# The last 14 weight pieces of a two-layer trunk come as row halves with a bounded number in flight

### Which function is being tuned?

```python
def reference(x, w_in, w_o, attn_sink, rel_bias, pool_w, pool_scale, norm_mix, norm_ffn,
              w_gate, w_up, w_down, norm_final):
    bias = _band_bias(rel_bias)
    nq = N_Q_HEADS * HEAD_DIM
    nkv = N_KV_HEADS * HEAD_DIM
    for l in range(DEPTH):
        h = _rmsnorm(x, norm_mix[l])
        z = h @ w_in[l]
        q = z[..., :nq]
        k = z[..., nq:nq + nkv]
        v = z[..., nq + nkv:nq + 2 * nkv]
        p = z[..., nq + 2 * nkv:]
        a = _window_sink_attention(q, k, v, attn_sink[l], bias)
        m = _multiscale_pool(p, pool_w[l], pool_scale[l])
        x = x + jnp.concatenate([a, m], axis=-1) @ w_o[l]
        h = _rmsnorm(x, norm_ffn[l])
        x = x + (jax.nn.silu(h @ w_gate[l]) * (h @ w_up[l])) @ w_down[l]
    return _rmsnorm(x, norm_final)
```

### What was edited?

Pieces 70 to 81 (`PACED` to `LAST - 2`) come as two transfers of 64 rows each with a semaphore for each half; before a half is issued, SyncE waits until the half three places ahead of it has landed. Pieces 82 and 83 keep their column parts (2 and 4) and take the same rule by half pieces; pieces 80 and 81 lose their column parts. `arrived` waits for both row halves. Beside this TensorE's stream has fewer instructions: waits on conditions that an earlier wait covers are left out, `keep_warm` does one matmul of 512 columns behind four of the last pieces in place of two of 256 behind eight, and the final gain is spread by 4 transposes in place of 8 matmuls, for which VectorE writes it in another layout.

```diff
LATE_ORDER = (1, 5, 2, 6, 3, 7, 0, 4, 8, 9)
 LAST = L * NP - 1
-PARTS = {LAST - 3: 2, LAST - 2: 2, LAST - 1: 2, LAST: 4}
+PARTS = {LAST - 1: 2, LAST: 4}
+
+
+PACED = LAST - 13
...
-        final_wide = work[:, 6 * P:6 * P + BANK].rearrange("p (k t) -> p k t", k=KT)
+        final_wide = work[:, 6 * P:6 * P + BANK].rearrange("p (k n) -> p k n", n=P)
         final_gain = work[:, 3 * BANK:4 * BANK]
...
         part_loaded = {n: [sem(f"part_loaded{n}_{i}") for i in range(1, PARTS[n])] for n in PARTS}
+        upper_loaded = {n: sem(f"upper_loaded{n}") for n in range(PACED, LAST - 1)}
         hi_ready = sem("hi_ready")
...
                 sources += [w_gu[l, i] for i in range(N_GU)] + [w_dn[l, i] for i in range(N_DN)]
+
+            def half_landed(n, half):
+                if half and n in upper_loaded:
+                    sp.wait_ge(upper_loaded[n], 16)
+                elif half and n in part_loaded:
+                    sp.wait_ge(part_loaded[n][parts(n) // 2 - 1], 16)
+                else:
+                    sp.wait_ge(loaded[buffer_of(n)], landed(n))
+
             sp.dma_start(x_home[:, :], xT_in).then_inc(xT_loaded, 16)
...
                     sp.wait_ge(piece_done, n - RING + 1)
-                for part, signal in zip(piece_parts(n), [loaded[buffer_of(n)]] + part_loaded.get(n, [])):
-                    sp.dma_start(piece(n)[:, part], source[:, part]).then_inc(signal, 16)
+                if n < PACED:
+                    sp.dma_start(piece(n), source).then_inc(loaded[buffer_of(n)], 16)
+                elif n < LAST - 1:
+                    half_landed(n - 2, 1)
+                    sp.dma_start(piece(n)[0:CH, :], source[0:CH, :]).then_inc(loaded[buffer_of(n)], 16)
+                    half_landed(n - 1, 0)
+                    sp.dma_start(piece(n)[CH:P, :], source[CH:P, :]).then_inc(upper_loaded[n], 16)
+                else:
+                    for i, (part, signal) in enumerate(zip(piece_parts(n), [loaded[buffer_of(n)]] + part_loaded[n])):
+                        if i < parts(n) // 2:
+                            half_landed(n - 2, 1)
+                        else:
+                            half_landed(n - 1, 0)
+                        sp.dma_start(piece(n)[:, part], source[:, part]).then_inc(signal, 16)
             sp.wait_ge(y_first_ready, 1)
...
             v.reciprocal(rstd[:, 3:4], rms[:, 3:4]).then_inc(rstd_ready, 1)
-            v.tensor_copy(final_wide, cols[:, C_FINAL:C_FINAL + KT].unsqueeze(2).to_broadcast([P, KT, CH])).then_inc(final_wide_ready, 1)
+            v.tensor_copy(final_wide.rearrange("p k (h t) -> p k h t", h=2),
+                          cols[:, C_FINAL:C_FINAL + KT].rearrange("p (h k) -> p k h", h=2).unsqueeze(3).to_broadcast([P, KT // 2, 2, CH])).then_inc(final_wide_ready, 1)
             v.wait_ge(rstd_ready, 4)
...
                     pe.wait_ge(loaded[buffer_of(n)], landed(n))
+                    if n in upper_loaded:
+                        pe.wait_ge(upper_loaded[n], 16)
             def turn_x(e):
                 for h in range(2):
             def project_first(n, into, older, k0, k1, width):
-                pe.wait_ge(xg_ready, (k1 - 1) // (KT // 2) + 1)
                 arrived(n)
...
             def project_own(n, into, k0):
-                pe.wait_ge(xg_ready, 7 if n >= NP + GU0 else 6)
                 arrived(n)
...
                 pe.wait_ge(hi_ready, split_count(n))
-                pe.wait_ge(x_hi_ready, k0 // (KT // 2) + 1)
+                if n < GU0 + 2:
+                    pe.wait_ge(x_hi_ready, n - GU0 + 1)
                 products(x_hi, w_hi, start=True)
...
                 products(x_hi, w_lo)
-                pe.wait_ge(x_split, k0 // (KT // 2) + 1)
+                if n < GU0 + 2:
+                    pe.wait_ge(x_split, n - GU0 + 1)
                 products(x_lo, w_hi, stop=True).then_inc(piece_done, 1)
...
                 mm.then_inc(piece_done, 1)
-            def keep_warm(products):
-
-                for _ in range(products):
-                    pe.matmul(b[7][:, 0:HALF], ident, pool_rows[:, 0:NG, :], start=True, stop=True)
+            def keep_warm():
+
+                pe.matmul(b[7], ident, pool_mat[:, :, :, :].rearrange("p g w q -> p (g w q)"), start=True, stop=True)
             pe.wait_ge(rel_ready, 1)
...
             mm.then_inc(bias_gathered, 1)
+            pe.wait_ge(xg_ready, 1)
             project_first(0, b[0], b[2], 0, KT // 2, BANK)
...
             mm.then_inc(squares_summed, 1)
+            pe.wait_ge(xg_ready, 2)
             project_first(1, b[0], b[2], KT // 2, KT, BANK)
...
                     pe.wait_ge(xg_ready, 4)
-                if u >= 4:
-                    pe.wait_ge(act_ready, u - 3)
                 for i in range(2):
...
                     turn_act(UNITS - 1)
-                pe.wait_ge(act_split, i + 1)
+                if i <= 2:
+                    pe.wait_ge(act_split, i + 1 if i < 2 else UNITS)
                 accumulate_split(DN0 + i, 2 * i, i == 0, i == N_DN - 1)
...
             pe.transpose(b[5][:, 0:P], z[:, 0, 0:P], ident).then_inc(k_turned, 1)
+            pe.wait_ge(xg_ready, 6)
             project_own(NP + Q0, b[1], 0)
...
                 pe.transpose(b[u % 2][:, 0:P], act1[u % 2], ident).then_inc(act1_turned, 1)
+            pe.wait_ge(xg_ready, 7)
             for u in range(UNITS):
-                if u >= 4:
-                    pe.wait_ge(act1_ready, u - 3)
                 for i in range(2):
...
                     for k in range(KT // 2):
-                        for h in range(2):
-                            mm = pe.matmul(b[3][h * CH:(h + 1) * CH, k * P:(k + 1) * P], final_wide[:, h * KT // 2 + k, :], ident, start=True, stop=True)
+                        mm = pe.transpose(b[3][:, k * P:(k + 1) * P], final_wide[:, k, :], ident)
                     mm.then_inc(final_spread, 1)
...
                     turn_act1(UNITS - 1)
-                pe.wait_ge(act_own_ready, i + 1)
-                if 2 <= i < N_DN - 1:
-                    keep_warm(2)
+                if i <= 2:
+                    pe.wait_ge(act_own_ready, i + 1 if i < 2 else UNITS)
+                if N_DN - 5 <= i < N_DN - 1:
+                    keep_warm()
```

### What did one profiled run look like?

One profiled execution on the slowest core, in us unless ns is written; L12 is line 12 of the kernel. 1 busy time (PEld: TensorE's weight loads), 2 busy tenths in 40 slices (PEclk: granted clock), 3 DMA queues, 4 the chain that ended last, 5 costly groups with the idle time before them and its releaser, 6 DMA issues.

```text
span 281.4 us, 3503 instructions; the slowest of 8 cores (277.0 to 281.4 us)
## 1 busy us (share of the span) xinstructions
PE 252.7 (90%) x1376; PEld 165.8 (59%) x1376; DVE 131.6 (47%) x157; ACT 112.9 (40%) x165; POOL 105.8 (38%) x60
## 2 busy tenths in 40 slices
PE   0799999887999999998999999987999996799983
PEld 0545566436888888886877646523666653455551
DVE  0519017367799999999599631312211110000001
ACT  2301228467887777873984020451311110110002
POOL 2019100463899999999599700000000000000000
PEclk9999999999999999999999999999999999999998
DMA  6999999999999999999999999999999999999961
GB/s 156 321 316 350 344 337 346 342 344 345 331 304 330 325 351 348 328 330 344 330 335 326 338 334 352 331 340 347 330 349 330 345 333 337 327 347 292 328 217 42
DMA packets 13616, 90.03 MB, mean 320 GB/s; under 512 B 1536, under 2 KB 1696, under 8 KB 3360
## 3 DMA queue, kind: packets, MB, share of 16 engines
q1 hardware_dynamic: 13328, 89.53, 95.1%
q10 hardware_dynamic: 272, 0.28, 0.4%
HBM read 89.54 MB, written 0.26 MB: 319 GB/s over the span
## 4 chain that ended last, share of the span: by engine, by line
PE 46%; DMA 26%; DVE 21%; ACT 4%; issue 1%; ACTq 0%
DVE w_lo L592 15%; DMA late<-in_w_gu 13%; DMA raw<-in_w_dn 11%; PE banks L859 10%; PE banks L803 7%; PE banks L832 5%; PE banks L815 4%; PE banks L824 4%; DMA tabs<-in_tabs 3%; PE banks L881 3%; PE banks L850 2%; PE banks L891 2%; PE banks L807 2%; ACT w_hi L397 2%; DVE work L730 2%; DVE work L728 1%
## 5 line engine op out<-in xcount | busy, mean ns | idle before, releaser
L585 POOL TENSOR_TENSOR w_lo<-raw,w_hi 128x640 fp32r<-128x640 f32 x33 | 95.2, 2917 | 35.7 <-ACT w_hi L397 35.7
L592 DVE TENSOR_TENSOR w_lo<-raw,w_hi 128x1408 fp32r<-128x1408 f32 x33 | 77.2, 2371 | 11.7 <-ACT w_hi L397 11.6
L397 ACT ACTIVATE w_hi<-raw 128x2048 fp32r<-128x2048 f32 x33 | 62.6, 1914 | 9.4 <-PE banks L832 5.1
L824 PE MATMUL banks<-late,x_own 128*64 128x256 f32 x208 | 24.2, 382 | 4.4 <-DMA late<-in_w_gu 2.6
L832 PE MATMUL banks<-w_hi,x_hi 128*128 128x512 f32 x88 | 24.6, 401 | 0.9 <-ACT x_hi L461 0.9
L832 PE MATMUL banks<-w_hi,x_lo 128*128 128x512 f32 x88 | 23.6, 390 | 0.0
L832 PE MATMUL banks<-w_lo,x_hi 128*128 128x512 f32 x88 | 23.6, 390 | 0.0
L824 PEld LDWEIGHTS banks<-late,x_own 128*64 128x64 f32 x208 | 14.9, 137 | 11.8 <-issue 3.5
L767 DVE SCALAR_TENSOR_TENSOR work<-banks,rstd,work 128x128 f32<-128x128 f32 x11 | 3.9, 351 | 38.0 <-ACT work L519 38.0
L824 PE MATMUL banks<-raw,x_own 128*64 128x256 f32 x176 | 20.5, 383 | 0.6 <-DMA raw<-in_w_gu 0.6
L519 ACT ACTIVATE work<-banks,rstd 128x128 f32<-128x128 f32 x11 | 4.1, 368 | 38.2 <-PE banks L824 38.2
(11 more groups left out here) (188 smaller groups left out, 299.4 us busy)
## 6 DMA issues: line engine op xcount, KB each, us to landing
raw<-in_w_gu SPq DMA_DIRECT2D x31, 1024.0 KB, 32.2
late<-in_w_gu SPq DMA_DIRECT2D x13, 1024.0 KB, 28.5
raw<-in_w_dn SPq DMA_DIRECT2D x11, 1024.0 KB, 11.7
late<-in_w_dn SPq DMA_DIRECT2D x7, 1024.0 KB, 33.9
raw<-in_w_in SPq DMA_DIRECT2D x6, 1024.0 KB, 10.1
late<-in_w_in SPq DMA_DIRECT2D x4, 1024.0 KB, 16.4
late<-in_w_o SPq DMA_DIRECT2D x4, 1024.0 KB, 27.0
raw<-in_w_o SPq DMA_DIRECT2D x4, 1024.0 KB, 10.7
```

The costliest lines, as they stand in the source:

```text
L397: a.activation(w_hi[:, place(n), :], piece(n), ACT.Copy).then_inc(hi_ready, 1)
L585: g_.tensor_tensor(w_lo[:, place(n), LO_DVE:], piece(n)[:, LO_DVE:], w_hi[:, place(n), LO_DVE:].bitcast(F32), ALU.subtract).then_inc(lo_po ...
L592: v.tensor_tensor(w_lo[:, place(n), 0:LO_DVE], piece(n)[:, 0:LO_DVE], w_hi[:, place(n), 0:LO_DVE].bitcast(F32), ALU.subtract).then_inc(lo_ ...
L824: mm = pe.matmul(into[h * CH:(h + 1) * CH, 0:HALF], x_own[:, k0 + k, 0:CH], piece(n)[:, k * BANK + h * HALF:k * BANK + (h + 1) * HALF], st ...
```

### How long did it take before?

| what | before |
|---|---|
| median of 3 runs | 282.11 us |
| the profiled execution's own time | 283.33 us |
| its span on the slowest core | 281.4 us |
| spans of the 8 cores | 277.0 to 281.4 us |
| TensorE (PE) busy | 252.7 us, 90%, 1376 matmul records |
| VectorE, ScalarE, GpSimd busy | 131.6, 112.9, 105.8 us |
| moved by DMA | 90.03 MB, mean 320 GB/s |
| the weights' queue, share of 16 DMA engines | 95.1% |
| granted TensorE clock, slowest core | 0.995 |

### What happened to the run time?

The edit cost 7.9% of the run time.

The changed kernel takes 305.39 us (median of 5 runs), against 282.24 us for the kernel before in the same comparison: a ratio of 1.0786, 95% interval 1.0742 to 1.083, or some 22 us more.

What follows compares the result with a forecast made beforehand. The prediction took the weights' stream to set the pace in the stage changed, with TensorE nearly keeping up. It summed 282.1 - 1.5 + 0.5 to about 281.1 us, with a range of 278.3 to 284.6 us.

Steps and rivals of the forecast that it cites:

- The sum: Whole kernel: 282.1 us, less 1.5 for a more even stream end, plus 0.5 at the paced start, about 281.1 us.
- the rival: Paced weights' stream: three halves too few to hide issue and completion, about 289 us; slower by over 2% had chance 0.08.
- the start of the paced stretch: Weights' stream where pacing begins: engines that are ahead wait for the one behind, losing half a us or so.
- the way to a slower kernel that the prediction named: Paced stream: three halves under way too few, losing 0.3 us in each of 28 halves, about 289 us; slower chance 0.08.
- The gain from an even end: End of weights' stream: last part lands 2 to 3 us sooner with pacing, of which 1 to 2 us is gained.
- The reason given for the small size: Last three pieces: TensorE works without a real pause from 269.15 us, so only waits ahead of them can go.
- The fewer TensorE instructions: Four earlier pieces: about 4.5 us of engine time freed where TensorE waits for transfers anyway, so no gain.

### Why was the prediction wrong?

The forecast was 281.1 us, within 2% of before; the kernel took 305.39 us, where the one before took 282.24.

**The main cause is which rows make a half.** The sum priced pieces by their bytes and took it that half a piece of 64 rows moves like any other half. It does not: with rows 0 to 63 in one transfer and rows 64 to 127 in the next, the stream runs at about 219 GB/s where it ran at about 325 (315 to 338 in the four stretches of 10 us from 230 us on), and the DMA engines are as busy as before (share 0.99 to 1.03 from 240 us on). For the twelve pieces so cut, 12 x 1.049 MB = 12.58 MB, that is 57.4 us in place of 38.7, so about 19 us. A run with these row halves but with no bound on how many are under way took 301.95 us, 1.068 times before: this form alone makes about 19 of the 22 us. The same number of rows and bytes, taken as even and odd rows and also unbounded, ran at 337 to 343 GB/s and took 283.63 and 284.01 us, where the kernel before took 282.65 to 284.01 us beside it. A deep queue does not help the neighbouring rows on the core that sets the time (218 to 223 GB/s). It does on others: in the same execution one core's rate climbed from 239 to 275 GB/s and it ended 8.6 us earlier. Both fit engines that follow the same queue in order, all in one half of the partitions at a time unless some get a half ahead; that reason is inferred, and no run shows single engines.

These runs show that the choice of the 64 rows sets the rate; they do not show on which side of the transfer. Rows 0 to 63 of a piece are also one block of 512 KB in memory and the even rows are not, so these runs change what is read together with the partitions that are written.

The Trainium skill, page "SBUF — State Buffer", section "Door 1: The DMA port swizzle", says that partitions 0 to 63 reach 8 of the 16 ports through which DMA writes, and 64 to 127 the other 8, and gives about 218 GB/s for 8 ports. The rates of the slowest cores here, 205 to 223 GB/s, agree with it, and so do the alternate rows, which by its table reach all ports. The same page, section "Can I just issue two DMAs to hit both halves?", says that two such transfers serialize; the run with the deep queue agrees on its slowest core, and not on the one that reached 275 GB/s. This rule was not among the rivals of the prediction, and should have been: a change of the rows of a transfer is a change of its rate.

**The price of the bound was put in the rival and not in the sum.** The sum allowed 0.5 us for the start of the paced stretch and nothing for the rest of it; the way to a slower kernel that the prediction named, too few halves under way, gave 289 us, by a loss of 0.3 us for each of 28 halves. With alternate rows three halves under way took 290.87 us, 1.0297 times before (about 8 us), and five took 282.67 us, 0.9985 times (0.9954 to 1.0017). So for the bound taken alone this rival had the right mechanism and nearly the right size; of the 22 us of the changed kernel it is the smaller part. The numbers to see it by: a half takes 5.6 us from issue to landing with three under way, 3 x 0.524 MB / 5.6 us = 281 GB/s, and at the 325 GB/s of before it would have to take 4.8; the DMA share falls to 0.83 to 0.90, so the engines run empty at times. In the changed kernel this cost is mostly hidden: a half takes 7.2 us at the slow rate, the engines stay busy, and the bound adds only about 3 us (305.39 against 301.95 us), part of it the dip where the paced stretch begins (151 GB/s in one slice of 2.65 us).

**The gain from an even end did not come.** The forecast had 1 to 2 us from a less ragged end of the stream. With alternate rows and five halves under way the stream of the slowest core ends sharply (375, 67, 0 GB/s in slices of 2.125 us), and the time is still that of before. The reason given for the small size held: TensorE works without a pause through the last three pieces, 268.24 to 274.84 us, as it did before from 269.15 to 276.21 us. And the ragged end was read from one core. The end of the stream in the kernel before, in slices of 0.625 us from 256 us on, first core 6, the slowest, whose tail the prediction priced, then core 3 of the same execution:

```profile
GB/s 315 301 223 216 288 223 190 275 347 341 308 315 288 341 419 367 321 315 302 269 265 315 341 279 184 180 141 98 69 52 16 0 0 0 0 0 0 111 282 26
GB/s 301 262 229 210 249 354 400 420 419 439 387 282 361 292 285 265 223 334 315 305 328 190 95 23 0 0 0 0 0 0 144 262 13 0 0 0 0 0 0 0
```

Core 6 has seven slices on the way down, from 184 to 16 GB/s, and core 3 has three, from 190 to 23. With the old transfers kept and only the TensorE and VectorE edits made, the slowest core also had three (75, 10, 26), and with alternate rows and a deep queue the end was nearly as sharp as with five halves under way (381, 161, 0 GB/s in slices of 2.125 us). So a deep queue doesn't by itself make the end ragged.

**The fewer TensorE instructions were read right, near enough.** The forecast was nothing; alone they gave 281.64 us, 0.9972 times before (0.9953 to 0.9992), at a granted clock of 1.00 from 250 to 270 us. The clock of 0.83 in the changed kernel goes with the slow stream: TensorE waits longer (14.3 us for seven of the eleven `w_down` pieces on one core, against 1.7 us before and 6.5 us with the old transfers and the TensorE and VectorE edits alone, where the warming matmuls taken out at four pieces, 1.13 us each, had filled as much), is granted the lower of its two levels, 1.2 GHz, for part of the time, and the 16 records of one of the last pieces take 3.32 us in place of 2.17. That is about 1 us at the end. Whether the warming matmuls taken out would have kept the clock up beside the slow stream was not tried.

**Left open.** Column halves with three under way took 295.09 us, 4 us more than alternate rows with the same bound. Their rows are 4 KB long and 128 to a transfer where the others are 8 KB and 64; that this is the reason was not tried, nor were column halves of these pieces without a bound.

### What carries over to other kernels?

Cut a transfer by alternate rows, not into the two blocks of 64 partitions, where the bytes are the same and the rate is two thirds (column halves were faster than the blocks too, 295.09 against 305.39 us with three under way). A bound on transfers under way is a bound on the rate: the bytes under way divided by the time from issue to landing, as the profile lists it. That time grows with the number under way (5.6 us with three halves, 8.1 with five), so the quotient tells the rate that a run reached and not what another bound would give; raise the bound until the DMA share is back at 1.0 and the rate at that of the unbounded stream (here three halves, 281 GB/s, were too few, and five, 324, were enough). A DMA share of 1.0 doesn't mean that the engines move what they could; read it beside the GB/s.

### What was not expected of the hardware?

- The DMA engines show a busy share of 1.00 to 1.03 at 218 to 223 GB/s and of 1.00 to 1.02 at 337 to 343 GB/s; only the rate tells the two apart, so at the lower rate the same bytes keep the engines busy for longer.
- The two costs do not add: three halves under way cost about 8 us with alternate rows and about 3 us with neighbouring ones. The slower stream needs fewer bytes under way: its engines stay busy (1.01 to 1.03) with three.
- With neighbouring rows and a deep queue the eight cores, which all do the same, end 291.5 to 300.1 us from their start in one execution and 279.9 to 300.4 in another; before the change they were within 277.0 to 281.4 us.
- The granted clock is no simple function of the busy share. In the changed kernel it was 0.83 with TensorE busy 6.19 of 10 us and 1.00 in the next ten with 4.61; with alternate rows and three halves under way it was 1.00 with 5.23 of 10 us and 0.83 with 7.54, part of which is the lower clock's own doing, as it lengthens the matmuls.
